# Another bank order for layer one's output units, one low-part subtraction per weight unit, and later pair sums and kept rows

**Profile.** One profiled execution on the slowest core, in us unless ns is written; L12 is line 12 of the kernel. 1 busy time (PEld: TensorE's weight loads), 2 busy tenths in 40 slices (PEclk: granted clock), 3 DMA queues, 4 the chain that ended last, 5 costly groups with the idle time before them and its releaser, 6 DMA issues.

```text
span 1572.9 us, 24543 instructions
## 1 busy us (share of the span) xinstructions
PE 1505.5 (96%) x10084; PEld 1301.2 (83%) x10084; DVE 1252.4 (80%) x1813; ACT 882.6 (56%) x1220; POOL 238.2 (15%) x184
## 2 busy tenths in 40 slices
PE   6999989999999999999999899999999988999998
PEld 2889888999988987999999668888877846678886
DVE  1858798777878985599895579999968877489995
ACT  3537536455443663455543658787754474467773
POOL 3250000000005100000001410026620300300041
PEclk9999999999999999999999999999999989999999
DMA  9853497999956647578884279999974903599993
GB/s 339 288 174 129 153 315 256 360 310 339 322 169 203 191 161 269 185 259 296 275 294 164 104 262 385 397 366 370 388 262 153 315 15 113 212 342 376 371 363 134
DMA packets 184703, 408.10 MB, mean 259 GB/s; under 512 B 7608, under 2 KB 136048, under 8 KB 166032
## 3 DMA queue, kind: packets, MB, share of 16 engines
q1 hardware_dynamic: 170688, 334.53, 60.5%
q0 software_dynamic: 11264, 63.49, 10.8%
q10 hardware_dynamic: 2640, 8.52, 1.4%
HBM read 397.08 MB, written 9.45 MB: 258 GB/s over the span
## 4 chain that ended last, share of the span: by engine, by line
PE 82%; DVE 8%; ACT 4%; DMA 2%; issue 2%; POOL 1%; SPq 0%; POOLq 0%; ACTq 0%; DVEq 0%
PE psum L736 79%; DVE w_lo L2047 1%; DVE gu_lo L2081 1%; DVE acc L2070 1%; PE psum L1464 1%; DMA raw<-in_w_ada 1%; ACT w_hi L1541 1%; DVE tmp L2099 1%; ACT att_room L1971 1%; PE psum L1036 1%; DVE h_lo L2108 1%; DVE tmp L2285 1%; PE psum L1250 1%; PE psum L1285 1%; DVE stats L2627 0%
## 5 line engine op out<-in xcount | busy, mean ns | idle before, releaser
L2047 DVE TENSOR_TENSOR w_lo<-raw,w_hi 128x1024 fp32r<-128x1024 f32 x250 | 305.1, 1262 | 79.5 <-ACT w_hi L1541 79.4
L736 PE MATMUL psum<-h_hi,w_lo 128*128 128x256 f32 (+1 forms) x1280 | 338.7, 288 | 1.0 <-DVE w_lo L2047 1.0
L736 PE MATMUL psum<-h_lo,w_hi 128*128 128x256 f32 (+1 forms) x1280 | 338.9, 288 | 0.0
L1541 ACT ACTIVATE w_hi<-raw 128x2048 fp32r<-128x2048 f32 x125 | 238.6, 1910 | 94.6 <-PE psum L736 36.4
L736 PE MATMUL psum<-h_hi,w_hi 128*128 128x256 f32 (+1 forms) x1280 | 262.6, 297 | 7.3 <-DVE tmp L2285 5.7
L736 PEld LDWEIGHTS psum<-h_hi,w_lo 128*128 128x128 f32 x1280 | 248.5, 194 | 2.5 <-DVE w_lo L2047 1.2
L736 PEld LDWEIGHTS psum<-h_lo,w_hi 128*128 128x128 f32 x1280 | 248.6, 194 | 1.3
L2070 DVE SCALAR_TENSOR_TENSOR acc<-raw,cond,acc 128x1024 f32<-128x1024 f32 x182 | 238.9, 1321 | 4.6
L736 PEld LDWEIGHTS psum<-h_hi,w_hi 128*128 128x128 f32 x1280 | 198.9, 195 | 31.9 <-issue 17.6
L2081 DVE TENSOR_TENSOR gu_lo<-raw,gu_hi 128x2048 fp32r<-128x2048 f32 x92 | 206.6, 2287 | 14.8 <-ACT gu_hi L1558 14.8
L1558 ACT ACTIVATE gu_hi<-raw 128x2048 fp32r<-128x2048 f32 x96 | 178.4, 1907 | 6.0 <-DMA raw<-in_moe_wg 5.9
(11 more groups left out here) (287 smaller groups left out, 2725.4 us busy)
## 6 DMA issues: line engine op xcount, KB each, us to landing
raw<-in_w_ada SPq DMA_DIRECT2D x48, 1024.0 KB, 6.7
raw<-in_w_mod SPq DMA_DIRECT2D x48, 1024.0 KB, 5.9
raw<-in_w_in SPq DMA_DIRECT2D x34, 1024.0 KB, 5.5
raw<-in_w_up SPq DMA_DIRECT2D x32, 1024.0 KB, 5.9
raw<-in_w_down SPq DMA_DIRECT2D x32, 1024.0 KB, 5.6
raw<-in_moe_wg SPq DMA_DIRECT2D x32, 1024.0 KB, 7.1
raw<-in_moe_wu SPq DMA_DIRECT2D x32, 1024.0 KB, 7.7
dn_raw<-in_moe_wd SPq DMA_DIRECT2D x32, 1024.0 KB, 7.2
```

The costliest lines, as they stand in the source:

```text
L736: return e.matmul(o, lhs, rhs, start=start, stop=stop, skip_group_check=True)
L1541: e.activation(flat_unit(w_hi[:, split_slot(u)]), raw[:, slot, :], ACT.Copy).then_inc(*w_rounded.on(u))
L2047: e.tensor_tensor(flat_unit(w_lo[:, split_slot(u), k]), raw[:, slot, part], plain(flat_unit(w_hi[:, split_slot(u), k])), ALU.subtract).the ...
```

**Old kernel.**

- time, median of 3 runs: 1576.4 us (1570.94 to 1579.62)
- the profiled execution, its own time: 1575.97 us
- its span: 1572.9 us
- granted TensorE clock, mean: 0.979
- TensorE matmul busy: 1505.5 us (96%)
- VectorE busy: 1252.4 us (80%)
- ScalarE busy: 882.6 us (56%)
- GpSimd busy: 238.2 us (15%)
- share of the last-ending chain on TensorE, on VectorE: 82%, 8%

**Computes.**

```python
def hybrid_layer(x, c, ...):
    mod = jax.nn.silu(c) @ w_ada + b_ada
    sh1, sc1, gt1, sh2, sc2, gt2 = jnp.split(mod, 6, axis=-1)
    h = adaln(rms_norm(x, g_mix), sh1, sc1)
    proj = h @ w_in
    ...
    y_a = swa_attention(q_a, k_a, v_a, sinks) @ w_o_swa
    y_b = moba_attention(q_b, k_b, v_b) @ w_o_moba
    mixed = jax.nn.sigmoid(gate_a) * y_a + jax.nn.sigmoid(gate_b) * y_b
    x = x + gt1[:, None, :] * (mixed @ w_out)
    h = adaln(rms_norm(x, g_mlp), sh2, sc2)
    u = jnp.square(jax.nn.relu(h @ w_up))
    x = x + gt2[:, None, :] * (u @ w_down)
    return x
```

**Modification.** Seven things are changed. In layer 0 the four w_out units go to PSUM banks 2, 3, 0, 1 in place of 0, 1, 2, 3. In layer 0 VectorE makes the last w_o gates before the low part of w_out's second unit, and the modulation rows fed with that unit come behind its weights. The low part of a weight unit is one subtraction of 128x2048 in place of two of 128x1024, and TensorE waits for the whole. `pace` moves two modulation loads of layer 0 from the w_out units to the gate projections of the attention. Two of the raw products go one step later. The pair sums of the window stage and of the last w_o stage are placed one pair later in TensorE's order. The first kept rows go behind the last down product.

```diff
-PRODUCT_STEPS = (75, 75, 76, 76, 77, 78, 78, 79)
+PRODUCT_STEPS = (75, 75, 76, 76, 78, 78, 79, 79)
...
-    pace = [0.6] * 9 + [0.0] * 8 + [0.5] * 4 + [1.15] * 4 + [1.0, 0.0, 1.5, 1.5] + [0.86] * 28
+    pace = [0.6] * 9 + [0.25] * 8 + [0.5] * 4 + [0.65] * 4 + [1.0, 0.0, 1.5, 1.5] + [0.86] * 28
...
+        OUT_BANKS = ((2, 3, 0, 1), (0, 1, 2, 3))
...
-                            e.wait_ge(*w_rest.at(g, k // 4))
+                            e.wait_ge(*w_rest.at(g, 1))
...
-                                e.wait_ge(*w_rest.at(g, part))
+                                e.wait_ge(*w_rest.at(g, 1))
...
-                    b = j
+                    b = OUT_BANKS[l][j]
...
-                            e.wait_ge(*w_rest.at(g, k // 4))
+                            e.wait_ge(*w_rest.at(g, 1))
...
-                if t % 2 and t > 1:
-                    sum_pair(stage, t - 3, t == 3, S2)
+                if t % 2 and t > 3:
+                    sum_pair(stage, t - 5, t == 5, S2)
+            sum_pair(stage, 4, False, S2)
...
+                downs(slots - 1)
                 ahead = 2
                 for t in range(ahead):
                     kept_rows(t)
-                downs(slots - 1)
...
-                if j:
-                    sum_pair(stage, 2 * j - 2, j == 1, S)
+                if j >= 2:
+                    sum_pair(stage, 2 * j - 4, j == 2, S)
+            sum_pair(stage, 4, False, S)
...
-                        for half in range(2):
-                            k = slice(half * DT // 2, (half + 1) * DT // 2)
-                            part = slice(half * UNIT // 2, (half + 1) * UNIT // 2)
-                            e.tensor_tensor(flat_unit(w_lo[:, split_slot(u), k]), raw[:, slot, part],
-                                            plain(flat_unit(w_hi[:, split_slot(u), k])), ALU.subtract).then_inc(
-                                *w_rest.on(u, half))
+                        e.tensor_tensor(flat_unit(w_lo[:, split_slot(u)]), raw[:, slot, :],
+                                        plain(flat_unit(w_hi[:, split_slot(u)])), ALU.subtract).then_inc(*w_rest.on(u, 1))
...
+                def mix_low(q):
+                    ya = tbuf(2 * (q % 2)).rearrange("p (m n) -> p m n", n=S)
+                    c = slice(2 * q, 2 * q + 2)
+                    e.wait_ge(*rounded.at("mix", l, q))
+                    e.scalar_tensor_tensor(out=h_lo1[:, c, :], in0=ya, scalar=0.5, in1=plain(h_hi1[:, c, :]),
+                                           op0=ALU.mult, op1=ALU.subtract).then_inc(*rest.on("mix", l, q))
...
-                            add_x(psum[:, q, m * S:(m + 1) * S], l, 2, 2 * q + m, 0).then_inc(
+                            add_x(psum[:, OUT_BANKS[l][q], m * S:(m + 1) * S], l, 2, 2 * q + m, 0).then_inc(
                                 *added.on("out", l, 2 * q + m))
-                    if j < 7:
+                    if l == 0 and j == 4:
+                        mix_low(2)
+                        mix_low(3)
+                        late = table.feeds[g0 + 20]
+                        feed(g0 + 20, [f for f in late if f[1][0] == "w"] + [f for f in late if f[1][0] != "w"])
+                    if j < 7 and (l, j) != (0, 3):
                         feed(g0 + 17 + j)
...
-                    if 1 <= j <= 4:
-                        e.wait_ge(*rounded.at("mix", l, q))
-                        c = slice(2 * q, 2 * q + 2)
-                        e.scalar_tensor_tensor(out=h_lo1[:, c, :], in0=ya, scalar=0.5, in1=plain(h_hi1[:, c, :]),
-                                               op0=ALU.mult, op1=ALU.subtract).then_inc(*rest.on("mix", l, q))
+                    if 1 <= j <= 2 or l and j in (3, 4):
+                        mix_low(q)
```

**Estimate beforehand.** TensorE was taken to bound the kernel, busy for 1505.5 of 1572.9 us, so only its idle places pay. The terms 4.5 + 3 + 1 - 0.5 = 8 us off 1576.4 gave 1568 us, range 1561 to 1577.

**Effect.** The edit saved 1.2% of the run time.

The changed kernel takes 1556.4 us (median of 4 runs, 1554.48 to 1559.85), beside 1577.4 us for the kernel before in the same comparison. The ratio is 0.9879 with a 95% interval of 0.9856 to 0.9901, so 19 us less (16 to 23) by the ratio, and 21 us by the two medians. (The layer called one in the title is layer 0 of the text, the first.)

What follows compares the result with a forecast made beforehand.

Steps and rivals of the forecast that it cites:

- Layer 0, 4.5 us: Layer 0 between w_o and w_out: new banks and an earlier gate remove TensorE's 5.66 us wait, 4.5 us back.
- Pair sums, 1 us: Stages whose pair sums move later: TensorE waits less for GpSimd, but ScalarE still sets the stage's end, 1 us gained.
- Kept rows, 3 us: Both expert stages: down product and kept rows fill TensorE's waits for gathered rows and y_hi, 3 us gained.
- The single subtraction, 0.5 us lost: Weight units' low parts: first half lands up to 1.1 us later; with two modulation loads moved, 0.5 us lost.
- Late halves: Weight units: late low parts stall TensorE 1.1 us in a dozen of 125, DMA takes w_out's gain: about 1585 us.

**Why the prediction was wrong.**

**The main cause of the outcome.** TensorE no longer stands at three places: between w_o and w_out in layer 0 (5.66 us), in the last w_o stage of the second block (2.21 and 1.57 us) and at the ends of the two expert stages (2.43 us for gathered rows and 0.69 us for y_hi, the rounded rows of the last tile, at the first, 0.77 and 0.69 us at the second). With the parts that act there put alone into the kernel before, it took 1563.0 us, ratio 0.9908 (0.9877 to 0.9939), which is 14.5 (9.6 to 19.4) of the 19 us. In the traces these places became 4.9, 5.7 and 4.6 us shorter, against 4.5, 1 and 3 us in the forecast. The remaining 5 us are not clear of the intervals. The raw products' steps (1.6 us, in the traces) are part of them, and the single subtraction may be (1.4 to 6.9 us by itself; undoing it in the changed kernel cost nothing measurable, to within 5 us).

**What the sum left out: TensorE's clock.** The mean span over the runs fell by 19.6 us (1574.4 to 1554.8). The clock deficit (span times one minus the granted clock, the most that the lower clock can have cost) fell by 8.8 us of that (38.3 to 29.5), and the rest by 10.8 us (1536.1 to 1525.3). The forecast of 8 us priced idle time alone. That it comes near those 10.8 is partly luck, as its terms were off one by one and the split is coarse. The windows of the kernel before around its longest wait, then those of the changed kernel (busy PE, PEld, DVE, ACT, POOL, granted clock, DMA), show what the clock does behind such a wait:

```profile
208.00:212.00 4.00, 1.02 (x9) 0.81 (x7) 3.45 (x4) 2.43 (x2) 0.00 (x0) 1.00 0.95 298
212.00:216.00 4.00, 1.32 (x6) 1.32 (x7) 3.96 (x7) 0.02 (x1) 0.48 (x1) 0.55 0.92 318
216.00:220.00 4.00, 4.00 (x24) 4.00 (x24) 3.96 (x4) 2.41 (x2) 0.63 (x2) 0.60 1.00 385
```

```profile
204.00:208.00 4.00, 4.00 (x36) 4.00 (x35) 3.31 (x6) 1.90 (x2) 0.00 (x0) 1.00 1.05 387
208.00:212.00 4.00, 4.00 (x35) 4.00 (x35) 3.89 (x4) 2.97 (x3) 1.11 (x2) 1.00 0.68 214
212.00:216.00 4.00, 4.00 (x36) 4.00 (x35) 3.96 (x4) 0.00 (x0) 0.00 (x0) 1.00 0.79 271
```

Before, TensorE is busy for 1.02 of 4 us, then resumes at a granted clock of 0.55 to 0.60, mostly the level of 1.2 GHz, and gets 24 matmuls done in 4 us instead of 36. After, it doesn't stand in these 12 us and keeps 2.4 GHz. The Trainium skill, "TensorE: Matmul & The Clock Gate", section "HAM oscillation — how this bites in real kernels", says that long waits let the clock fall back and the next work starts at the lower one; this trace agrees (0.55 behind the wait). Here that gain isn't kept: the changed kernel waits 1.46 us for a pair of squares at 219.63 us and has a dip of its own behind it (granted clock 0.57 from 220 to 224 us), so from layer 0's last gate to the reciprocal of its MLP norm it took 31.7 us, as before (31.5). From the first gate to that reciprocal the gain is 4.7 us (53.64 to 48.95), less than the idle time of the wait. In the last w_o stage it is more than the idle time (below). So the clock is a price that some waits carry and some don't, and the sum had it at nothing.

**Layer 0, 4.5 us: right.** The wait of 5.66 us before the first w_out product was to go, and it went. From the first to the last w_o gate of layer 0 the kernel took 17.3 us instead of 22.2, 4.9 us less. With its banks, order and pace put back alone that was 22.0 us again and the kernel took 1562.8 us. The MLP behind it stayed at 203 of 204 us.

**Pair sums, 1 us: the step that failed most.** The argument was that ScalarE's squares and roundings still set the end of the stages in which these sums move. The list of waits gave 6.1 us in all, and it was not looked up in which stage they lay. In the last w_o stage, where 3.78 of them lay, that end is not the limit. ScalarE's and then TensorE's timeline there, before the change:

```profile
1332.75 1.92 ACT L1541 ACTIVATE w_hi<-raw 128x2048 fp32r<-128x2048 f32 x1 [8.52 <-DMA raw<-in_attn_wo]
1334.58 0.70 ACT L1569 ACTIVATE tmp<-x 128x256 f32<-128x256 f32 x2
...
1341.15 1.92 ACT L1558 ACTIVATE gu_hi<-raw 128x2048 fp32r<-128x2048 f32 x1 [5.87 <-DMA raw<-in_moe_wg]
1342.97 0.70 ACT L1569 ACTIVATE tmp<-x 128x256 f32<-128x256 f32 x2
```

```profile
1336.56 0.61 PE L736 MATMUL psum<-cst,tmp 128*128 128x1 f32 x4 [2.21 <-POOL tmp L2660]
...
1344.59 0.61 PE L736 MATMUL psum<-cst,tmp 128*128 128x1 f32 x4 [1.57 <-POOL tmp L2660]
```

The squares come behind a rounding that waits for its weights (8.52 and 5.87 us), and TensorE, in order, stood for the sum with the next w_o product ready to go. One product later the sum is there and TensorE doesn't wait:

```profile
1328.65 0.50 PE L737 MATMUL psum<-cst,tmp 128*128 128x1 f32 x4
```

From the second attention's last product to the norm's reciprocal the kernel took 31.4 instead of 37.1 us, and 37.9 us with these sums alone put back: 5.7 to 6.5 us, of which up to 1.7 to 3.4 us is clock deficit. The kernel with these sums put back took 1560.9 us beside 1556.4, which is not clear of noise; the stretch is what shows it. In the window stage, the other place where sums moved, there was no gain: 33.9 us with the old sums and 32.3 to 34.7 us with the new. There TensorE still waits for a pair, 1.53 us after and 1.27 us before.

**Kept rows, 3 us: too small.** The forecast had the waits for gathered rows and for y_hi go, less something for the rounding of the hidden rows. From the last gate or up product of the first expert stage to the reciprocal of the attention norm the kernel took 25.1 instead of 28.5 us, and from that of the second stage to the end 20.7 instead of 21.9 us, 4.6 us in all. With the kept rows alone put back ahead of the last down product, the waits came back (0.75, 0.78, 0.55, 0.69 us at the first stage) and the kernel took 1565.4 us (1557.3 to 1570.2). In the trace of that kernel the last down product ran at a granted clock of 0.57 and the first stretch took 31.9 us; in the kernel before, with such waits too, it ran at full clock.

**The single subtraction, 0.5 us lost: wrong in its sign or nothing.** Late halves were feared to stall TensorE; it waited for w_lo once, 1.0 us, before and after. VectorE's 16.8 us less busy time bought little either: with the single subtraction as the only change the kernel took 1572.0 us, ratio 0.9973 (0.9956 to 0.9991). Moving two modulation loads, priced with it, was not run alone. The Trainium skill, "VectorE: DVE Perf Modes", section "The TRN2 errata — SBUF-src ops pay a fixed extra latency per instruction", says that one large tile pays that cost once and small tiles pay it each. The traces agree: 250 halves kept VectorE busy for 305.2 us and 125 whole ones for 289.4 us, 0.13 us less per unit.

**Not counted: the raw products' steps.** They took 1.6 us off layer 1's w_out stage (36.4 to 34.8 us), all of it clock deficit (1.7 to 0 us). Before, a raw product waited for VectorE, 2.54 us in this timeline of TensorE, and the granted clock behind it was 0.75 (620 to 624 us). After, TensorE stands there about as long, but in two waits of 0.78 and 1.67 us, and the clock stays at 1.00.

```profile
618.34 1.70 PE L736 MATMUL psum<-raw,cond 128*2 128x512 f32 x6 [2.54 <-DVE gain L2033]
```

**What stays open.** The single subtraction's share, 0 to 7 us, is not settled. The second attention took 62.2 to 62.3 us in all three kernels with two subtractions and 57.8 to 60.7 us in the five with one, and its deficit moved with it (6.8 against 1.7 to 5.1 us), but what shifts the clock there was not isolated. The time up to layer 0's first w_o gate parts the kernels in the same way (191.1 to 191.8 us against 187.9 to 189.4), one trace of each; part of that lies before the first subtraction. Why the window stage took about 2 us more than before in most kernels with the three parts is open too.

**What to carry to other kernels.**

On an engine that runs in order and sets the span, look up each wait by stage, at what stands ready behind it, before it is called covered by the stage's end: a sum that is not yet needed is cheap one product later. Price a wait of TensorE as its idle time, with the lower clock of the work behind it as a range on top: in the last w_o stage waits of 3.8 us were worth 5.7 us, in layer 0 one of 5.66 us was worth 4.7 us, and at the end of an expert stage much the same waits were followed by the lower clock in one kernel and by the full one in another. A total of an engine's busy time that falls by as much as the span (VectorE, 16.8 against 17.7 us) proves nothing until that part is undone alone: with the two subtractions put back VectorE was busy for 15.8 us more on them, and the kernel took 1558.2 us beside 1556.4.

**What the hardware showed that was not expected.**

The granted clock can make a large part of a difference that looks like scheduling: before the change it took up to 38.3 of 1574.4 us, and after it up to 29.5 of 1554.8. The same stage came out with different clocks in kernels that do not differ there (the second attention in the five kernels with one subtraction, 57.8 to 60.7 us, deficit 1.7 to 5.1 us), so a stage's time has to be read with its granted clock beside it. And the listed clock isn't all: in the first 31 us the same eight matmuls took 1.94 us in one trace and 1.06 us in another, with the granted clock listed as 1.00 in both.
